# Small rows last in the load queue, a first weight unit in two loads, and a reordered start of a two-block kernel

**Profile.** How to read it: one execution, slowest core, us unless ns; L and a number is a source line. 1 busy time by engine, 2 the same in 40 slices (tenths; PEclk the granted TensorE clock), 3 DMA queues, 4 the chain that set the end, 5 groups by cost and what they waited for, 6 DMA issues and landing times.

```text
span 2157.1 us, 31634 instructions
## 1 busy us (share of the span) xinstructions
PE 2122.8 (98%) x12176; PEld 1833.6 (85%) x12176; DVE 1265.1 (59%) x1673; ACT 811.2 (38%) x1324; POOL 1037.7 (48%) x723
## 2 busy tenths in 40 slices
PE   7999999999999999999999999999999999999999
PEld 7999987899999998888797778878888888888787
DVE  2899998900049975740006645766566665666754
ACT  3444554112148852220226754342222222222453
POOL 2788951152246745022295631165556555655700
PEclk9999999999999999999999999999999999999999
DMA  4111122321100024221302023111111111111421
GB/s 141 57 42 40 47 90 82 117 73 40 40 20 1 1 79 147 79 67 52 118 1 84 2 89 108 59 40 49 58 58 39 58 49 58 54 43 49 176 71 57
DMA packets 128699, 136.65 MB, mean 63 GB/s; under 512 B 7024, under 2 KB 113264, under 8 KB 128462
## 3 DMA queue, kind: packets, MB, share of 16 engines
q1 hardware_dynamic: 128590, 135.11, 19.2%
HBM read 118.29 MB, written 16.81 MB: 63 GB/s over the span
## 4 chain that ended last, share of the span: by engine, by line
PE 87%; DVE 4%; POOL 3%; issue 2%; ACT 2%; DMA 1%; SPq 0%; POOLq 0%; ACTq 0%; DVEq 0%
PE PS L374 47%; PE PS L2670 18%; PE PS L2002 3%; POOL side_sum L603 2%; PE PS L2042 2%; PE PS L2013 2%; PE PS L424 2%; PE PS L2055 2%; PE PS L413 2%; PE PS L2383 2%; PE PS L1301 1%; PE PS L1334 1%; PE PS L1715 1%; POOL wl L350 1%; DMA x_stage<-in_x_dram 1%
## 5 line engine op out<-in xcount | busy, mean ns | idle before, releaser
L2869 DVE TENSOR_TENSOR ff_acc<-ff_acc,PS 128x512 f32<-128x512 f32 x320 | 217.0, 686 | 186.2 <-PE PS L374 185.6
L374 PE MATMUL PS<-xh,wh 128*128 128x352 f32 (+2 forms) x944 | 288.3, 337 | 1.1 <-ACT silu_z L557 1.1
L374 PE MATMUL PS<-xl,wh 128*128 128x352 f32 (+2 forms) x944 | 286.3, 335 | 0.0
L374 PE MATMUL PS<-xh,wl 128*128 128x352 f32 (+2 forms) x944 | 285.9, 334 | 0.0
L2585 POOL TENSOR_TENSOR xl<-raw,xh 128x512 fp32r<-128x512 f32 x120 | 164.9, 1383 | 135.1 <-ACT xh L2722 135.1
L654 DVE SCALAR_TENSOR_TENSOR PS<-glu,conv_vec,PS 128x1040 f32<-128x1040 f32 (+2 forms) x196 | 228.5, 1235 | 1.1
L374 PE MATMUL PS<-wh,xh 128*128 128x256 f32 (+1 forms) x712 | 208.1, 316 | 1.7 <-ACT r_silu L1607 0.8
L374 PE MATMUL PS<-wl,xh 128*128 128x256 f32 (+1 forms) x712 | 206.8, 314 | 0.0
L374 PE MATMUL PS<-wh,xl 128*128 128x256 f32 (+1 forms) x712 | 206.3, 313 | 0.0
L374 PEld LDWEIGHTS PS<-xh,wh 128*128 128x128 f32 x944 | 175.3, 189 | 9.1 <-issue 1.3
L374 PEld LDWEIGHTS PS<-xl,wh 128*128 128x128 f32 x944 | 175.0, 188 | 8.0
(11 more groups left out here) (454 smaller groups left out, 4976.6 us busy)
## 6 DMA issues: line engine op xcount, KB each, us to landing
rows<-h_rows SPq DMA_DIRECT2D x24, 512.0 KB, 3.5
dn_raw<-in_w_ffn_down_dram SPq DMA_DIRECT2D x22, 512.0 KB, 3.6
raw<-in_gla_w_in_dram SPq DMA_DIRECT2D x10, 1024.0 KB
raw<-in_w_ffn_gate_dram SPq DMA_DIRECT2D x20, 512.0 KB
raw<-in_w_ffn_up_dram SPq DMA_DIRECT2D x20, 512.0 KB
raw<-in_conv_w_in_dram SPq DMA_DIRECT2D x16, 512.0 KB
raw<-in_w_in_dram SPq DMA_DIRECT2D x8, 1024.0 KB
h_rows<-rows SPq DMA_DIRECT2D x16, 512.0 KB, 2.6
```

Of the source, the lines that this page charges most:

```text
L374: last = nc.tensor.matmul(out_of(c, cn), s, x[:, c0:c0 + cn], start=n == 0 and m == 0, stop=n == len(terms) - 1 and m == 2)
L2869: nc.vector.tensor_tensor(x, x, PS[:, dn_bank(p, n), :], ALU.add).then_inc(dn_left, 1)
```

**Old kernel.**

| | us |
|---|---|
| time, median of 3 runs | 2158.01 (2157.75 to 2158.42) |
| the profiled execution | 2158.88, its span 2157.1 |
| TensorE busy in the span | 2122.8 (98%) |
| VectorE, GpSimd, ScalarE busy | 1265.1, 1037.7, 811.2 |
| TensorE's waits in the first 420 us for token loads | 12.4 (9.4 for tokens, 3.0 for the meta rows) |
| TensorE's waits in the first 420 us for ScalarE's `silu_z` | 1.1 |

**Reference program.**

```python
h = concatenate([meta, x], axis=1)                 # 16 + 1024 rows
u = h @ w_in + b_in                                # 1024 -> 3 * 1024
a, ga, z = split(u, 3)
glu = a * sigmoid(ga)
c = depthwise_conv(glu, w_dw, taps=31, causal) + b_dw
c = silu(layer_norm(c, norm_g, norm_b))
y = (c * silu(z)) @ w_out + b_out
h = layer_norm(ALPHA * h + y, post_ln_g, post_ln_b)
# then a gated linear attention mixer, and a second block with attention, pooling, a feed-forward part and a final gate
```

**Modification.** The load of the 31 tap rows is split into one of 16 rows and one of 15, and all small rows are loaded after the last token tile instead of after the fourth. The two loads of weight unit 0 are issued one after the third token tile, one after the fourth (tile 0 being the meta rows), each with a semaphore of its own, so GpSimd can begin at the first half. TensorE does the first product after five turns, two turns, the second product, the last two turns, and then the small rows' transposes. ScalarE makes unit 1's high part between tiles 6 and 7 and leaves the first products after all tiles. VectorE, not GpSimd, multiplies the first gated tile.

```diff
+        def load_half(sp, u, s):
+            return sp.dma_start(raw[:, :, s * P:(s + 1) * P], I["conv_w_in"][0][:, u * P + s * D:u * P + s * D + P]
+                                .rearrange("(k p) n -> p k n", p=P))
...
         def inputs_sync(sp):
-            rows = [(0, TAPS, I["conv_w_dw"][0]), (TAPS, 1, I["conv_b_dw"]), (TAPS + 1, 1, I["conv_norm_g"]),
+            half = TAPS // 2 + 1
+            rows = [(0, half, I["conv_w_dw"][0][0:half]), (half, TAPS - half, I["conv_w_dw"][0][half:TAPS]), (TAPS, 1, I["conv_b_dw"]), (TAPS + 1, 1, I["conv_norm_g"]),
...
-                if t == 1:
-                    load_unit(sp, 0)
+                if t == 2:
+                    load_half(sp, 0, 0).then_inc(raw_ready, 16)
                 if t == 3:
-                    for r0, m, src in rows:
-                        sp.dma_start(vec_rows[r0:r0 + m, :], src).then_inc(vec_in, 16)
+                    load_half(sp, 0, 1).then_inc(p_in, 16)
+            for r0, m, src in rows:
+                sp.dma_start(vec_rows[r0:r0 + m, :], src).then_inc(vec_in, 16)
...
             for t in range(5):
                 turn(t)
-            pe.wait_ge(vec_in, 80)
+            pe.wait_ge(pool_start, 5)
+            conv_chunk_products(pe, 0)
+            turn(5)
+            turn(6)
+            pe.wait_ge(unit_ready, 1)
+            conv_chunk_products(pe, 1)
+            turn(7)
+            turn(8)
+            pe.wait_ge(vec_in, 96)
             for k in range(KT):
                 last = nc.tensor.transpose(PS[:, 3, k * NV:(k + 1) * NV], vec_rows[:, k * P:(k + 1) * P], ident[0:NV, 0:NV])
             last.then_inc(vec_turned, 1)
-            turn(5)
-            pe.wait_ge(pool_start, 5)
-            conv_chunk_products(pe, 0)
-            turn(6)
-            turn(7)
-            pe.wait_ge(unit_ready, 1)
-            conv_chunk_products(pe, 1)
-            turn(8)
...
-            for t in range(6):
+            for t in range(7):
                 high(t)
+            unit_high(act, 1, 1)
+            high(7)
+            high(8)
             act.wait_ge(vec_ready, 1)
             conv_chunk_left(act, 0)
-            for t in range(6, len(TILES)):
-                high(t)
             conv_chunk_left(act, 1)
...
-            pool.wait_ge(raw_ready, raw_count(0))
             for half in range(2):
                 cols = slice(half * P, (half + 1) * P)
+                pool.wait_ge((raw_ready, p_in)[half], 16)
...
-                    if u < 8:
+                    if 0 < u < 8:
                         pool.wait_ge(conv_left, q + 1)
+                        pool.wait_ge(glu_ready, u)
                         x = glu[:, u, PAD:]
                         nc.gpsimd.tensor_tensor(x, x, gate_part[u % 2][:], ALU.mult).then_inc(glu_ready, 1)
...
+            dve.wait_ge(conv_left, 6)
+            nc.vector.tensor_tensor(glu[:, 0, PAD:], glu[:, 0, PAD:], gate_part[0][:], ALU.mult).then_inc(glu_ready, 1)
             for k in range(KT):
                 for j in range(half):
                     if k > 0:
```

More of the change, by code:

```diff
@@ L311, in load_unit @@
                 for s in range(2):
-                    sp.dma_start(raw[:, :, s * P:(s + 1) * P], I["conv_w_in"][0][:, u * P + s * D:u * P + s * D + P]
-                                       .rearrange("(k p) n -> p k n", p=P)).then_inc(raw_ready, 16)
+                    load_half(sp, u, s).then_inc(raw_ready, 16)
                 return
@@ L339, in raw_count @@
                 return 64
-            return 16 * (units.index(u) + 1 + (min(u + 1, 8) if u not in U_Z + U_F else 0))
+            return 16 * (units.index(u) + 1 + (min(u, 7) if u not in U_Z + U_F else 0))
         def unit_high(act, u, slot):
@@ L432, in turn_blocks @@
             return last
+        p_in = sem("p_in")
         pool_start, vec_in, vec_turned, vec_ready = sem("pool_start"), sem("vec_in"), sem("vec_turned"), sem("vec_ready")
@@ L499, in inputs_vector @@
                                         xh[:, :, c0:c0 + n].bitcast(F32), ALU.subtract).then_inc(part_lo, 1)
-                if t == 4:
-                    dve.wait_ge(vec_turned, 1)
-                    nc.vector.tensor_copy(conv_vec[:].rearrange("p k r -> p (k r)"), PS[:, 3, 0:KT * NV]).then_inc(vec_ready, 1)
+            dve.wait_ge(vec_turned, 1)
+            nc.vector.tensor_copy(conv_vec[:].rearrange("p k r -> p (k r)"), PS[:, 3, 0:KT * NV]).then_inc(vec_ready, 1)
         conv_tile, conv_left = sem("conv_tile"), sem("conv_left")
@@ L572, in scale_tap @@
                 nc.scalar.activation(tap_part[n % 3][:], glu[:, k, VEC_TAPS + j:VEC_TAPS + j + T], ACT.Copy, scale=w).then_inc(tap_scaled, 1)
-            unit_high(act, 1, 1)
             for q in range(2, 6 * U_CO):
@@ L2944, in ffn_vector @@
             last_down(dve, 6, 10)
-        p_in = sem("p_in")
         (p_turned, p_ready, ff_std, ff_n, h4_done, h4_turned, act9_hi, act9_lo) = (
@@ L2989, in turn_p @@
         def turn_p(pe):
-            pe.wait_ge(p_in, 16)
+            pe.wait_ge(p_in, 32)
             pe.wait_ge(combined, comb_at(FPAIRS - 3, 5))
```

**Estimate beforehand.** The prediction took loads to bound the kernel where the change acts, then TensorE and later GpSimd. The fifth tile's 6.3 us should shift the whole program by 6 to 7 us, to 2151.3 us, 8 times in 10 between 2148.5 and 2154.0.

**Outcome.** About level: a run takes 0.4% less time than it did.

| | before | changed |
|---|---|---|
| time, median of 6 runs, us | 2158.51 (2157.75 to 2158.86) | 2149.64 (2148.49 to 2151.78) |
| ratio | | 0.996, 95% interval 0.9947 to 0.9973 |
| profiled execution: span, us | 2157.1 | 2148.4 |

The kernel became 8.9 us faster, inside the range of the prediction; the traced executions differ by 8.7 us.

The account below looks back on a forecast made before the run.

Parts of the forecast that it names:

- one slow stream: Loads at the start: the 31 small rows, 124 KB in one load, run at 27 GB/s and hold the fifth token tile.
- The fifth tile's turn: TensorE's turn of the fifth token tile: starts at 12.5 us instead of 18.81, 6.3 us gained.
- The same work elsewhere: TensorE before the third product: small rows' transposes and reordered turns gain nothing; third product at about 28.5 instead of 35.32 us.
- The slow first product: TensorE's first product near the start: left as it is, at 5.13 us.
- The shift to the end: From the third product to the program's end: everything comes 6 to 7 us earlier, with GpSimd still released by ScalarE.
- the way to a slower kernel: Late second weight unit and small rows block ScalarE until about 38 us; fourth product 8 us late, 2159.5 us; slower: 0.03.
- The first gated tile on VectorE: GpSimd before its release by ScalarE at 144.42 us: moving this tile frees GpSimd earlier but adds nothing.

**Why the prediction was right, and where its terms were not.**

**The main cause: one load of the 31 tap rows held the fifth token tile.** The prediction said that the rows act as one slow stream and that the tile waits behind them. That was right. In the kernel before, one DMA engine of sixteen (share 0.06 to 0.07) moved 25 to 29 GB/s from 17 to 21 us. Fifteen of the sixteen parts of the fifth tile had landed by 12.21 us, the last landed at 18.77, and TensorE could turn the tile only at 18.81 us. One reading was off: the prediction took the stream from 18 to 21 us for the rows, but these had all landed by 17.92 us, and what still moved was that engine's share of the tiles behind them. Splitting that load into 16 and 15 rows in the old kernel, in its old place, alone brought the tile's parts in together by 12.66 us and took the kernel from 2159.07 to 2151.66 us. With all other parts of the change but the rows in one load in their old place the time was 2158.3 us. The Trainium skill, "DMA: Bandwidth & Descriptors", section "Why a DMA increments its semaphore by 16 and not by 1", gives the rule: the number of engines is the largest up to 16 that divides the slowest dimension of both sides, so 31 rows use one engine, 16 use 16 and 15 use 15. The traces agree: for 31 with the share of 0.06, and for 16 and 15 with the counts on the small rows' semaphore, 42 with the split against 12 before, thirty more.

**The fifth tile's turn:** I put it at 12.5 us by summing the rates of the loads ahead of it; it came at 12.04. This term held, 6.8 us for 6.3. With the rows in one load behind all tokens the tile came at 11.94, so for this term the place is enough.

**"The same work elsewhere" was mis-sized.** I counted the reordered turns and the rows' transposes as no gain. With the 6.3 us of the turn that puts the third product at 29.0 us; I wrote 28.5, half a microsecond that no term of mine gives. It came at 27.07. Before the third product the chain had four turns ahead of it beside the fifth tile's. In the kernel before, the first of them took 1.90 us and the rows' transposes 1.00, while TensorE was still slow (granted clock 0.50); in the changed kernel they come after the first product, when two turns take 1.75 together and the transposes 0.62. That is 1.0 + 0.4 us. The slow first product, which I had left as it was, stayed so: 5.13 before, 5.05 after.

**The shift to the end** held: 8.25 us at the third product, 8.05 at the release of GpSimd near 136 us, 8.0 at 1027 us (a run of 432 matmuls in the chain starts at 1027.14 instead of 1035.14) and 8.7 at the end of the traced executions. The forecast for all of these was 6 to 7 us; what it lacked is the 0.5 us of the tile's turn and the 1.4 us of the turns and transposes. The last 0.7 us I didn't trace; in other runs that stretch came out anywhere from 0.8 us shorter to 0.6 us longer than in the kernel before.

**What the prediction took wrongly for the cure was the place alone.** It counted on the rows being loaded after all tokens and gave the cut into two loads no part in the sum. With the rows behind all tokens but in one load the kernel took 2154.36 us, only 4.7 us better and outside the range that I gave: the slow stream then delayed the second weight unit from 22.2 to 26.7 us, and TensorE waited 2.8 us for ScalarE. That is the way to a slower kernel that the prediction named, the fourth product held by ScalarE behind that unit, at a third of the size given (2.8 for 8 us); the split takes it away. That the time came inside the range is luck in this respect, as the split kept off a damage that the sum had left out.

**The first gated tile on VectorE** was to add nothing. It was not undone by itself; the traces show the same 1.1 us wait for `silu_z` with it and without, and GpSimd released by ScalarE in both. That it adds nothing is argued from these, not shown. The rest of the change together adds some 1.5 to 2 us to the split (2149.44 against 2151.2 us side by side), by intervals that overlap. Two reasons are argued from the traces and were not tested apart: the fifth tile comes 1.5 to 1.9 us earlier, as the third no longer lands behind the whole weight unit, and turns come after the slow start.

**What to carry to other kernels.**

Look in the DMA view for stretches at a sixteenth of the engines: a load with an awkward row count, small as it is (124 KB here), holds every later load that shares its engine: here the last sixteenth of each of four tiles came 4.7 to 6.6 us after the other fifteen. Cut such a load by rows before moving it; moved whole, it only holds another load, here 4.5 us of a weight unit's landing. At the start of a kernel, what TensorE does while it is slow costs up to twice (a tile's turn 1.97 us, later 0.87), so the small work looks better placed behind the first large product; no run moved it alone.

**What was not expected of the hardware.**

The time of TensorE's slow start differs between executions of one kernel: with the split alone the fifth turn and the first product took 1.07 and 3.85 us in one trace, 1.94 and 5.25 us in another, and the third product started 3.7 us apart. The timed executions show it too: of thirteen with the split alone seven took 2149.7 to 2151.2 us and six 2152.5 to 2153.7, and the two traced ones are one of each (2150.29 and 2153.40). The granted clock doesn't always tell of this. In the kernel before it stood at 0.50 (1.2 of 2.4 GHz) from 17 to 26 us, after TensorE had been idle from 13.1 us, and was back at 1.00 from 27 us. But in the second trace of the split alone it reads 1.00 all through that product:

```profile
15.00:19.00 4.00, 4.00 (x23) 3.60 (x22) 2.12 (x3) 1.18 (x2) 0.23 (x1) 1.00 0.79 245
19.00:24.00 5.00, 5.00 (x26) 4.99 (x25) 1.23 (x1) 0.85 (x1) 0.00 (x0) 1.00 0.71 212
```

The Trainium skill, "TensorE: Matmul & The Clock Gate", section "Seeing it yourself", warns that these records have been seen to be unreliable on trn2, and the trace agrees, with 5.25 against 3.85 us under the same 1.00. In such a stretch the durations are the better clock.

Issuing can be held as well. With the rows back behind the fourth tile of the changed kernel, SyncE spent 3.17 us on its first two issues of small rows, in two loads or with the tap rows in one (2.34 and 0.83 us). The two tap-row issues took 0.95 us in the changed kernel, and 0.95 and 1.08 us with the split alone in the kernel before, so the split is not what holds them. Why they are held, no run here tells.
